# Regrouping a diffusion backbone's attention stage: half groups of dense matmuls on both sides of the values' matmuls, later conditioning and query weights, and waits by chunk

### Which function is being tuned?

```python
mod = (silu(cond) @ w_mod + b_mod)
sh1, sc1, g1, sh2, sc2, g2 = split(mod, 6)
h = x * (1 + sc1) + sh1
q, k, v, u, bg, cg, ga, gc = split(h @ w_in, SPLIT_POINTS)      # d = 1024 -> 5120 columns
attn = merge_heads(attend(heads(q), heads(k), heads(v))) @ w_attn_proj
conv = (bg * short_conv(cg * u, conv_w, conv_b)) @ w_conv_proj
mix = (sigmoid(ga) * attn + sigmoid(gc) * conv) @ w_o
x = layer_norm(ALPHA * x + g1 * mix, ln1_g, ln1_b)
h = x * (1 + sc2) + sh2
f = square(relu(h @ w1 + b1)) @ w2 + b2
x = layer_norm(ALPHA * x + g2 * f, ln2_g, ln2_b)
```

### What was edited?

In a step's iteration one unit now stays ahead of the values' matmuls, and all others of that step go behind them. In layer 0 each conditioning group goes into the list three dense groups later. The queries' weights are asked for only when input tile 2 has landed. The first key group of each tile, and the first group of the first MLP matmul, wait for their input chunk by chunk (eight chunks) where they waited for the whole tile.

```diff
@@ beats
-        if n < 4 * len(mods) and n % 4 == 0:
+        if n < 4 * len(mods) and n % 4 == 3:
             units += [("mod", 0, mods[n // 4], 0), ("mod", 0, mods[n // 4], 1)]
@@ group
+                if chunks:
+                    e.wait_ge(*at(*chunks, kc))
@@ kv
-            e.wait_ge(*at("h", l, t))
+            if t == 4:
+                e.wait_ge(*at("h", l, t))
...
+                           chunks=("h", l, t) if t < 4 and i == 0 else None)
@@ attention (TensorE)
+            def dense(units):
+                for kind, i, j, half in units:
+                    if kind == "mod":
+                        mod_half_group(0, j, half)
+                    else:
+                        z_group(kind, l, i, j, dict(zt)[j], half, i == 0 and j == 0 and half == 0, i == 3 and j == zt[-1][0])
...
-                    for kind, i, j, half in between[b]:
...
+                    dense(between[b][:1])
                 if b >= 2:
...
+                if b < len(steps):
+                    dense(between[b][1:])
@@ w1
-            if g == 0:
-                e.wait_ge(*at("h2", l, t))
...
+                           lambda w, kc: HM[:, kc, tok(t)], chunks=("h2", l, t) if g == 0 and fc == 0 else None)
@@ vector_program, input of layer 0
-                                op0=ALU.mult, op1=ALU.add).then_inc(*sig("dve_out", ("h", 0, t)))
+                                op0=ALU.mult, op1=ALU.add).then_inc(*sig("dve_out", ("h", 0, t, c), ("h", 0, t)))
@@ gpsimd_program, start
-        for w in ("k", "v", "q"):
-            load_in(0, w)
+        load_in(0, "k")
+        load_in(0, "v")
+        e.wait_ge(*at("x", 2))
+        load_in(0, "q")
         e.wait_ge(*at("x", 4))
```

More of the change, by code:

```diff
@@ L465, in claim, with group @@
                 e.wait_ge(*at("psg_read", *freed))
-        def group(name, n, halves, lhs, rhs, part=None):
+        def group(name, n, halves, lhs, rhs, part=None, chunks=None):
             if not part:
@@ L499, in kv @@
                 loaded(*wk)
-            e.wait_ge(*at("h", l, t))
+            if t == 4:
+                e.wait_ge(*at("h", l, t))
             for i in range(4):
-                mm = group(("k", l, t, i), n, wk, lambda w, kc: w[:, i * 128:(i + 1) * 128], lambda w, kc: HM[:, kc, tok(t, n)])
+                mm = group(("k", l, t, i), n, wk, lambda w, kc: w[:, i * 128:(i + 1) * 128], lambda w, kc: HM[:, kc, tok(t, n)],
+                           chunks=("h", l, t) if t < 4 and i == 0 else None)
                 mm.then_inc(*sig("pe_out", ("psg", "k", l, t, i), *([("w_read",) + w for w in wk] if last and i == 3 else [])))
@@ L650, in w1 @@
                 mm = group(("w1", l, g, t, fc), TN[t], ww[fc // 4], lambda w, kc: w[:, (fc % 4) * 128:(fc % 4) * 128 + 128],
-                           lambda w, kc: HM[:, kc, tok(t)])
+                           lambda w, kc: HM[:, kc, tok(t)], chunks=("h2", l, t) if g == 0 and fc == 0 else None)
                 mm.then_inc(*sig("pe_out", ("psg", "w1", l, g, t, fc),
```

### What does the profiler show before the change?

One profiled execution on the slowest core, in us unless ns is written; L12 is line 12 of the kernel. 1 busy time (PEld: TensorE's weight loads), 2 busy tenths in 40 slices (PEclk: granted clock), 3 DMA queues, 4 the chain that ended last, 5 costly groups with the idle time before them and its releaser, 6 DMA issues.

```text
span 3866.5 us, 62691 instructions; the slowest of 8 cores (3837.2 to 3866.5 us)
## 1 busy us (share of the span) xinstructions
PE 3563.5 (92%) x21392; PEld 1779.3 (46%) x21392; DVE 1929.1 (50%) x3252; ACT 1579.0 (41%) x2594; POOL 490.2 (13%) x612
## 2 busy tenths in 40 slices
PE   4889997999989899899998999899998999989995
PEld 1433554555544355355544345445554335435553
DVE  2134647444562464744463455564445346474447
ACT  1575126111476812611156842531147761351123
POOL 1000004100020000311111000121012000030003
PEclk9999998999999999999999999999999999999998
DMA  9765322754245344285317443085535444142201
GB/s 216 162 128 113 64 41 35 113 78 68 34 146 130 75 105 70 38 125 85 58 42 219 108 104 61 12 119 82 80 44 175 124 123 80 24 66 44 44 1 77
DMA packets 220337, 339.62 MB, mean 88 GB/s; under 512 B 10112, under 2 KB 184192, under 8 KB 215424
## 3 DMA queue, kind: packets, MB, share of 16 engines
q0 software_dynamic: 178560, 178.80, 31.5%
q1 hardware_dynamic: 41472, 156.81, 12.4%
HBM read 455.64 MB, written 58.72 MB: 133 GB/s over the span
## 4 chain that ended last, share of the span: by engine, by line
PE 77%; DVE 8%; DMA 5%; issue 5%; ACT 4%; DVEq 0%; POOL 0%; ACTq 0%; SPq 0%; POOLq 0%
PE PS L474 68%; PE PS L576 4%; DVE X L1138 3%; PE PS L551 3%; DMA X<-mtab 2%; DMA kT_out<-SCR 2%; DVE X L1104 2%; DVE X L1141 1%; DMA RG<-w_in 1%; PE PS L489 1%; PE PS L637 1%; PE PS L638 1%; ACT HM L820 1%; DVE PT L1149 1%; DVE SCR L1116 1%
## 5 line engine op out<-in xcount | busy, mean ns | idle before, releaser
L474 PE MATMUL PS<-HM,RG 128*128 128x512 bf16 (+4 forms) x6624 | 1342.8, 352 | 104.1 <-DVE SCR L1116 49.4
L474 PEld LDWEIGHTS PS<-HM,RG 128*128 128x128 bf16 x6624 | 624.9, 99 | 721.2 <-issue 227.0
L847 ACT ACTIVATE ZB<-PT 128x512 bf16<-128x512 bf16 (+2 forms) x544 | 305.7, 562 | 1023.2 <-DVE PT L1149 1020.7
L1104 DVE SCALAR_TENSOR_TENSOR X<-PS,DER,X 128x512 f32<-128x512 f32 (+2 forms) x680 | 449.7, 667 | 462.6 <-PE PS L474 461.9
L1149 DVE TENSOR_SCALAR PT<-PS,CST 128x512 bf16<-128x512 f32 (+2 forms) x544 | 362.8, 667 | 368.8 <-PE PS L474 365.9
L474 PE MATMUL PS<-ZB,GK 128*128 128x512 bf16 (+2 forms) x2176 | 407.8, 347 | 5.8 <-DVE PT L1149 3.5
L807 ACT ACTIVATE PT<-PS 128x512 bf16<-128x512 f32 (+1 forms) x272 | 144.5, 531 | 540.9 <-PE PS L474 520.0
L474 PE MATMUL PS<-ZB,RG 128*128 128x512 bf16 (+2 forms) x1632 | 327.1, 347 | 0.0
L474 PEld LDWEIGHTS PS<-ZB,GK 128*128 128x128 bf16 x2176 | 209.0, 98 | 193.9 <-issue 11.3
L789 ACT ACTIVATE GK<-PS 128x1024 bf16<-128x1024 f32 (+2 forms) x248 | 234.3, 967 | 76.3 <-PE PS L551 75.4
L820 ACT ACTIVATE HM<-X 128x512 bf16<-128x512 f32 (+2 forms) x272 | 150.3, 553 | 244.7 <-PE PS L474 113.5
(11 more groups left out here) (116 smaller groups left out, 3558.0 us busy)
## 6 DMA issues: line engine op xcount, KB each, us to landing
X<-mtab SPq DMA_DIRECT2D x128, 448.0 KB, 4.5
RG<-w_in POOLq DMA_DIRECT2D x72, 512.0 KB, 12.6
SCR<-w_mod POOLq DMA_DIRECT2D x54, 512.0 KB, 7.5
RG<-w POOLq DMA_DIRECT2D x48, 512.0 KB, 7.7
GK<-w POOLq DMA_DIRECT2D x48, 512.0 KB, 16.9
xs<-X SPq DMA_DIRECT2D x9, 2048.0 KB, 8.0
X<-xs SPq DMA_DIRECT2D x9, 2048.0 KB, 20.5
QB<-w POOLq DMA_DIRECT2D x32, 512.0 KB, 12.0
```

Of the source, the lines that this page charges most:

```text
L474: mm = e.matmul(ps(*name)[:, 0:n], lhsT=lhs(w, kc), rhs=rhs(w, kc), start=(kc == 0), stop=(kc == nk - 1))
L847: e.activation(out=HID[k % 2][:, fc, 0:TN[t]], in_=pt("w1", l, g, t, fc)[:, 0:TN[t]], func=AF.Square).then_inc(*sig("act_out", ("ff", l, g ...
L1104: e.scalar_tensor_tensor(out=xt(t)[:, oc, :], in0=ps(*name)[:, 0:TN[t]], scalar=der(kind, t, oc), in1=xt(t)[:, oc, :], op0=ALU.mult, op1=A ...
```

### How fast was the old version?

| What | Before |
|---|---|
| lowest of three runs | 3870.65 us |
| profiled execution, its own time | 3868.25 us |
| its span, slowest core | 3866.5 us |
| spans of the eight cores | 3837.2 to 3866.5 us |
| TensorE matmuls busy | 3563.5 us, 92% of the span |
| VectorE busy | 1929.1 us, 50% |
| ScalarE busy | 1579.0 us, 41% |
| TensorE on the chain that ended last | 77% |

### What was predicted before the run?

TensorE, busy for 92% of the span, sets the end, so only its waits can be won: 24 + 12 + 5 + 8 = 49 us, less some 4 for the logarithm, 45 us, from 3870 to 3825 us; range 3790 to 3862 us.

### Faster or slower?

New time over old: 0.997, so close to no change.

The changed kernel took 3858.38 us, the median of 20 runs (lowest 3851.63). The kernel before, run beside it, took 3876.45 us (lowest 3858.98). The ratio of after to before is 0.997, with a 95% interval of 0.9955 to 0.9984: faster by 0.3%, or about 12 us, where 45 us were forecast. Executions in which the cores of one die ran at a lower clock throughout, which both kernels have, are left out of the ratio; they are why the median of the first three runs of before, 4119.02 us, lies so far above its lowest.

A forecast was written before the change was run, and what follows sets the result against it.

The forecast's parts named there:

- 24 us of eviction waits: Attention: with the values' matmuls between two dense units, VectorE's eviction is covered; about 24 of 30.4 us of TensorE waits go.
- some 4 us given back to ScalarE's logarithm: First step of each tile: values' matmuls start a unit earlier, still needing the previous tile's logarithm; some 4 us taken off.
- The strongest way to the other side: Attention: 76 first steps each lose about 1 us to the logarithm; late queries' weights cost 10 us; some 3890 us.
- The conditioning weights: First conditioning group: three groups later its weights should have landed, so its 12.6 us wait goes: 12 us off.
- 5 us of clock: After the conditioning wait, four matmuls take 1.86 us, later ones 1.02; a clock that doesn't fall may give 5 us.
- The start: Before attention: waits of 4.6 us for the second tile's input and 9.2 us for an eviction; 8 of 13.8 us won.
- The waits by chunk in later layers: Later layers: chunked input waits shorten no wait that the trace puts down to them; nothing gained.

### Why was the prediction partly right and came out too high?

The change made the kernel 0.3% faster, about 12 us, where 45 us (1.2%) were forecast. The time, 3858 us, lay near the upper end of the stated range of 3790 to 3862 us.

**The main cause.** One part of the change made nearly all of the gain, and another part, the split of the dense units, took some of it back. Moving the conditioning groups alone made layer 0's attention 13.1 us shorter and the kernel 0.43% faster. All parts but the split made it 0.52% faster. With the split added, the attention of layers 1 to 3, where of all parts only the split is at work, grew by 7.5 us in sum, layer 0's shrank by only 0.5 us, and 0.30% was left. Set against the sum of the forecast: of its 45 us, 25 were to come from the parts other than the split and 20 from the split. By the mean span of the cores over many runs, the other parts brought 20 us (3854.1 to 3834.3) and the split cost 8 us (3834.3 to 3842.5).

**The step that failed: the split was to win 24 us of eviction waits, with some 4 us given back to ScalarE's logarithm.** The eviction waits did fall, by 20 us (33.2 to 13.2, means of eight cores). But the waits for the logarithm rose by 18.7 us (13.8 to 32.5). The forecast had named this wait, and sized what comes back at 4 us. Four things were missed:

1. The two waits lie side by side. All 53 steps with more than one dense unit are steps whose values' matmuls are the first of a tile and wait for the logarithm; the split acts on these alone. Before, the second dense unit and the eviction ahead of it ran while ScalarE did a mask table's exponential (0.94 us) and the logarithm (0.59 us), which the values' matmuls need anyway. With one unit ahead, 1.04 us, TensorE comes to them sooner than the logarithm does.
2. Not every pair of units has an eviction between its members. Where the pair crosses from one group to the next, the split saved 0.55 us in most steps, not the 0.95 us that the wait shows, since the values' matmuls are shorter than the eviction. Where both are halves of one group there is nothing to save, and the split cost 0.1 to 0.8 us, in four places with 0.5 us more in the next step, whose new group then waited for the later eviction. Splitting only the first kind made the kernel 0.71% faster than before, with layers 1 to 3 at 148.4, 138.8 and 139.1 us instead of 153.7, 142.4 and 142.3.
3. In some steps the logarithm stands behind a mask table that comes late. There a unit ahead of the values' matmuls runs for nothing and a unit behind them costs its full time: one such step of layer 1 went from 3.5 to 6.1 us. With the tables of three of the four head pairs cut to 64 of 896 columns the split's cost over four layers fell from 7.0 to 2.9 us.
4. The split costs clock, for which the forecast had no term. In the attention of layers 1 to 3 the records show half the clock (1.2 of 2.4 GHz) for 9.4 us with the split and 0.9 us without it, at places where TensorE had just stood waiting, as for 1.39 us for the logarithm in layer 1. There the eviction waits saved and the logarithm's waits added nearly cancel (10.5 less, 10.7 more), idle time grew by 2 us, and busy time by 5.6 us. An estimate from these figures is that the clock makes up to some 4 us of that, half of the 8.5 us that were added at half clock; the rest of the busy time isn't explained.

**The strongest way to the other side** was just this, each first step waiting for the logarithm with the unit behind it lost. The mechanism was right and its weight too low. Its count was also wrong: a kernel with 20 first steps in layer 0 and 16 in each of three others has 68 of them, not 76. Nor do its terms lead to its time of 3890 us: 76 and 10 us on top of 3870 make 3956, and 3907 even with all 49 us won. Its other half, queries held up by 10 us, didn't come: the time up to the first attention became shorter.

**The conditioning weights: 12 us of wait and 5 us of clock.** This held. With the groups' later place alone, the first of them started with no wait, and layer 0's attention took 187.1 us instead of 200.2; TensorE's waits for weights there went from 11.7 us to nothing, and its busy time fell by 4.6 us (means of eight cores). The clock's share showed too: over that stretch of one core, the granted clock rose from 0.91 to 0.97 with the whole change, and the same matmuls were busy 160.9 us instead of 167.8. The sum failed in another way, since gains in that stretch don't add up: the split alone made it 10.8 us shorter, the moved groups alone 13.1 us, and the whole change 17.1 us. Once the wait for weights is gone, TensorE comes sooner to steps whose mask table isn't there. One of them took 2.7 us before, and 5.45 us with all parts but the split.

For the clock, the Trainium skill's page "TensorE: Matmul & The Clock Gate" (section "Terms") puts the penalty at about the throttled time multiplied by one less the fraction of the clock granted. On that core the records show half the clock for 37.5 us of this stretch before and for 10.2 us after, so by that rule an estimate of 13.7 us. The trace doesn't agree: busy time fell by 6.9 us. A part of the throttled time was the wait itself, in which there was nothing to slow down: TensorE was busy for only 24.6 of the 37.5 us and 6.7 of the 10.2 us, and half of that difference is 9.0 us. The last 2 us aren't explained.

**The start: 8 us of 13.8.** It gave 2.5 us, and one of the two waits had been misread. The forecast took 4.6 us as a wait for the second tile's input, to be shortened by waits chunk by chunk and by holding back the queries' weights. It was a wait for the values' weights: it ended at 60.1 us, when the last of these weights had landed (59.9 us) and VectorE's work on that tile still went on to 63.3 us. Waiting by chunk can't shorten it, and it didn't shrink (7.1 us before, 7.8 after, means of eight cores). The waits for ScalarE's evictions behind it, which the forecast had tied to output transfers, fell from 6.2 to 3.3 us. The two kernels without the start's parts took 152.3 and 152.4 us up to the first attention, the three with them and whole mask tables 149.6 to 150.0, so these parts brought it; which of them did wasn't tried. Beside the moved groups, the start's parts and the chunked waits came with a further 3.5 us in layer 0's attention (187.1 to 183.6); which of them brought it stays open.

**The waits by chunk in later layers: nothing.** This held: the stages between the attentions are unchanged within 1 us.

### What carries over to other kernels?

A wait that ends last hides the one that would have ended next: before moving work out of a wait, look at what else the engine would be waiting for at that moment, here another engine's queue. The releaser that a view names is inferred, so check that it had finished when the wait ended, and what else landed then. Filler work belongs ahead of a wait whose end it doesn't delay; moving it behind pays only where something frees up meanwhile, so decide it per step (does the next unit need an eviction?) and not for all steps alike. And where several parts of a change act on one stretch, their gains overlap, and one part's loss can hide in another's gain: the stage table by part showed in one look what the total of 0.3% hid.

### What did the runs show of the hardware?

That mask tables would hold up some steps was not expected. Each is a transfer of 448 KB, nearly as much as a piece of weights (512 KB). On core 6 of the changed kernel, the DMA view of 1249 to 1272 us, around the late table of layer 1 (first the queues: packets, MB, share of 16 engines; then the issues, with KB each and median us to landing):

```profile
q0 software_dynamic: 2112, 2.10, 61.3%
q1 hardware_dynamic: 683, 2.20, 34.4%
...
X<-mtab SPq DMA_DIRECT2D x5, 448.0 KB, 6.3
RG<-w_in POOLq DMA_DIRECT2D x2, 512.0 KB, 6.9
RG<-w_attn_proj POOLq DMA_DIRECT2D x2, 512.0 KB, 14.5
```

The two queues fill nearly 96% of the engines' time. Weights for the next stage go out as soon as their buffers come free, in the middle of attention, and the table takes 6.3 us where the median over the whole run is 4.4 us on this core. The Trainium skill's page "DMA: Bandwidth & Descriptors" (section "Issuing engines are not separate DMA queues") says that transfers started by different engines run on the same 16 DMA engines and interleave. The trace agrees, with 61.3% and 34.4% in one stretch; and even tables cut to a fourteenth left 7.1 of the 21.1 us that ScalarE waited for tables in attention. That holding back those weights would bring the tables in time wasn't tried.

The granted clock fell at short waits too, and not only to the long wait for weights in layer 0. Around TensorE's wait of 1.39 us for the logarithm in one step of layer 1 it fell to half (1.2 of 2.4 GHz) on seven of eight cores with the whole change. With all but the split TensorE waits there twice, 0.45 and 0.69 us with a unit between, and the clock stayed full on all eight; before the change, with the same two waits, it was at half on two.
